# Quarter-head state products with state updates between them, in a two-layer decoder trunk on 8 cores

**Profile.** How to read it: one execution, slowest core, us unless ns; L and a number is a source line. 1 busy time by engine, 2 the same in 40 slices (tenths; PEclk the granted TensorE clock), 3 DMA queues, 4 the chain that set the end, 5 groups by cost and what they waited for, 6 DMA issues and landing times.

```text
span 3950.2 us, 66011 instructions; the slowest of 8 cores (3934.6 to 3950.2 us)
## 1 busy us (share of the span) xinstructions
PE 3860.7 (98%) x23536; PEld 2165.7 (55%) x23536; DVE 1995.8 (51%) x3976; ACT 1141.3 (29%) x2141; POOL 313.7 (8%) x538
## 2 busy tenths in 40 slices
PE   7999989999999999999999999999999999999998
PEld 4666546555555666666654454545445566564443
DVE  3444566553455556543455654544435565435444
ACT  3121422145331223232332211334424221442112
POOL 0000011000000101000000001000000001000000
PEclk9999998999999999999999999999999999999999
DMA  7787677846744556767647346824565347232443
GB/s 152 155 155 124 89 105 127 189 89 146 148 81 74 96 99 132 129 109 116 116 85 77 49 97 146 147 57 97 154 130 93 70 81 138 55 65 59 92 93 81
DMA packets 169530, 423.84 MB, mean 107 GB/s; under 512 B 82592, under 2 KB 93600, under 8 KB 150816
## 3 DMA queue, kind: packets, MB, share of 16 engines
q0 software_dynamic: 78752, 305.43, 46.7%
q1 hardware_dynamic: 90464, 114.18, 10.6%
HBM read 696.26 MB, written 65.92 MB: 193 GB/s over the span
## 4 chain that ended last, share of the span: by engine, by line
PE 91%; DMA 5%; DVE 2%; issue 1%; ACT 1%; SPq 1%; DVEq 0%; POOL 0%; ACTq 0%; POOLq 0%
PE ps L711 44%; PE ps L724 22%; PE ps L935 6%; PE ps L783 5%; PE ps L960 3%; PE ps L772 2%; DMA Ud<-mt 1%; PE ps L882 1%; DMA mring<-ck 1%; PE ps L913 1%; DVE hF L1389 1%; DMA xT<-x 1%; PE ps L1023 1%; PE ps L990 1%; PE ps L697 1%
## 5 line engine op out<-in xcount | busy, mean ns | idle before, releaser
L711 PE MATMUL ps<-hF,fring 128*128 128x352 bf16 (+2 forms) x10240 | 1886.8, 343 | 16.2 <-DVE hF L1389 13.2
L711 PEld LDWEIGHTS ps<-hF,fring 128*128 128x128 bf16 x10240 | 996.9, 98 | 836.0 <-issue 40.8
L1425 DVE TENSOR_TENSOR gT<-sg,ps 128x512 bf16<-128x512 f32 (+2 forms) x640 | 379.0, 594 | 1279.0 <-PE ps L711 1131.9
L1408 DVE SCALAR_TENSOR_TENSOR xT<-ps,xT 128x384 f32<-128x384 f32 (+2 forms) x1440 | 842.7, 597 | 264.1 <-PE ps L724 115.4
L724 PE MATMUL ps<-gT,fring 128*128 128x512 bf16 (+2 forms) x5120 | 946.5, 343 | 8.4 <-DVE xT L1408 8.4
L1122 ACT ACTIVATE sg<-ps 128x512 f32<-128x512 f32 (+2 forms) x640 | 333.0, 522 | 1495.9 <-PE ps L711 1482.5
L724 PEld LDWEIGHTS ps<-gT,fring 128*128 128x128 bf16 x5120 | 499.0, 98 | 416.3 <-issue 17.0
L783 PE MATMUL ps<-mring,hM 128*128 128x512 bf16 (+1 forms) x1088 | 251.7, 384 | 6.2 <-DVE mt L1511 4.8
L935 PE MATMUL ps<-hM,mring 128*128 128x352 bf16 (+2 forms) x1280 | 233.2, 342 | 0.0
L1070 ACT ACT_TABLE_LOAD x165 | 211.7, 1283 | 3.0
L935 PEld LDWEIGHTS ps<-hM,mring 128*128 128x128 bf16 x1280 | 125.2, 98 | 103.2
(11 more groups left out here) (144 smaller groups left out, 2172.0 us busy)
## 6 DMA issues: line engine op xcount, KB each, us to landing
fring<-w1a POOLq DMA_DIRECT2D x64, 512.0 KB, 7.0
fring<-w3a POOLq DMA_DIRECT2D x64, 512.0 KB, 10.2
fring<-w2a POOLq DMA_DIRECT2D x64, 512.0 KB, 9.4
fring<-w1b POOLq DMA_DIRECT2D x64, 512.0 KB, 5.4
fring<-w3b POOLq DMA_DIRECT2D x64, 512.0 KB, 7.6
fring<-w2b POOLq DMA_DIRECT2D x64, 512.0 KB, 7.3
mring<-Td SPq DMA_DIRECT2D x26, 1024.0 KB, 7.2
mring<-w_in POOLq DMA_DIRECT2D x24, 1024.0 KB, 14.5
```

The lines of the kernel that those rows point to most:

```text
L711: q = mm(PF[key][:, 0:w], lhsT=self.wk(dd)[:, k, c0:c0 + 128], rhs=hF[:, k, o:o + w], start=(k == 0), stop=(k == 7))
L1408: q = stt(out=xT[:, dc, x0:x0 + w], in0=P[key][:, 0:w], scalar=scale, in1=xT[:, dc, x0:x0 + w], op0=ALU.mult, op1=ALU.add)
L1425: tt_(out=self.gT[:, fc, o:o + w], in0=self.sg[n % 2][:, 0:w], in1=PF[key][:, 0:w], op=ALU.mult).then_inc(*T.up("gT", (s, g, fc, t), frees ...
```

**Starting point.**

| what | value |
|---|---|
| time, median of 3 runs | 4306.0 us (3961.91 to 4426.77) |
| the profiled execution's own time | 3951.72 us |
| span of the profiled execution, slowest core | 3950.2 us (the eight: 3934.6 to 3950.2) |
| TensorE matmul busy | 3860.7 us, 98% |
| mean granted TensorE clock, by core | 0.985 to 0.987 |
| VectorE / ScalarE busy | 1995.8 us / 1141.3 us |
| state products, all 128 of them (L882) | 45.8 us busy |
| TensorE waits that a semaphore ended | 13.2 us for the FFN norm on VectorE, 20.8 us for norm squares on ScalarE, 9.9 us for DMA, the rest in small pieces |

**Computes.**

```python
    def step(s, inp):
        qc, kc, vc = inp
        scores = jnp.einsum('bhid,bhjd->bhij', qc, kc) * decay[None]
        o = (jnp.einsum('bhij,bhjv->bhiv', scores, vc)
             + jnp.einsum('bhid,bhdv->bhiv', qc, s) * q_dec[None, :, :, None])   # state products
        s = (s * chunk_dec[None, :, None, None]
             + jnp.einsum('bhjd,bhjv->bhdv', kc * k_dec[None, :, :, None], vc))  # state update
        return s, o
...
def trunk_layer(x, pos, conv_buf, ret_s, mem_k, mem_v, ...):
    x = x + 0.5 * swiglu(rmsnorm(x, g_ffn1), w1a, w3a, w2a)
    h = rmsnorm(x, g_mix)
    proj = h @ w_in
...
    conv_out, new_buf = conv_mixer(c_a, c_g, conv_buf, conv_w, conv_b, conv_ln_g, conv_ln_b)
    ret_out, new_s = retention_mixer(r_q, r_k, r_v, r_g, pos, ret_s, ret_gn_g)
    x = x + jnp.concatenate([conv_out, ret_out], axis=-1) @ w_out
    x = x + cross_attn(rmsnorm(x, g_ca), mem_k, mem_v, w_cq, w_co)
    x = x + 0.5 * swiglu(rmsnorm(x, g_ffn2), w1b, w3b, w2b)
    return x, new_buf, new_s
```

**Patch.** A state unit `ri` is now a quarter of a head (4 sequences), and the first four form head 0. After them, each of the other 12 quarters is followed by one unit of the state update (`rv0` or `rv1`). The last retention chunk (`r4`, chunk 8) comes after all of them, where it stood among the updates before. No product, addition or transfer is added or left out. All digits of `PLACES` are new.

```diff
     if X == "A":
+        state = [("ri", l, h, q) for h in range(4) for q in range(4)]
         rv = [(l, h, hf) for h in range(4) for hf in range(2)]
-        out += [("ri", l, 0), ("rv0",) + rv[0], ("ri", l, 1)]
-        tail = {1: ("ri", l, 2), 2: ("ri", l, 3), 3: ("r4", l, X, 8), 5: ("r4a", l, X, 8), 6: ("r4b", l, X, 8), 7: ("r5", l, X, 8)}
-        for n in range(8):
-            if n + 1 < 8:
-                out.append(("rv0",) + rv[n + 1])
-            if n in tail:
-                out.append(tail[n])
-            out.append(("rv1",) + rv[n])
+        turn = [("rv0",) + rv[0]]
+        for n in range(7):
+            turn += [("rv0",) + rv[n + 1], ("rv1",) + rv[n]]
+        turn.append(("rv1",) + rv[7])
+        out += state[:4]
+        for n in range(12):
+            out += [state[4 + n], turn[n]]
+        out += [("r4", l, X, 8), turn[12], ("r4a", l, X, 8), turn[13], ("r4b", l, X, 8), turn[14], turn[15], ("r5", l, X, 8)]
         out += conv_units(l, "S", 2)
...
-        def ri(i, l, h):
+        def ri(i, l, h, part):
             key = ("ri", l)
-            if h == 0:
+            if (h, part) == (0, 0):
                 pe.wait_ge(*PM.free(key, hold=True))
                 pe.wait_ge(*T.at("q32T", l))
             pe.wait_ge(*self.loaded(("S0", l, h)))
             S0 = self.s0(l, h)
-            for b in range(16):
+            for b in range(part * 4, part * 4 + 4):
                 q = mm(PM[key][:, h * 64 + 4 * b:h * 64 + 4 * b + 4], lhsT=S0[:, b, :], rhs=q32T[:, h * 64 + 4 * b:h * 64 + 4 * b + 4],
                        start=True, stop=True)
-            q.then_inc(*T.up("full", ("ri", l, h)))
-            if h == 3:
+            if part == 3:
+                q.then_inc(*T.up("full", ("ri", l, h)))
+            if (h, part) == (3, 3):
                 PM.drop(key)
```

More of the change, by code:

```diff
@@ L335 @@
 PLACES = (
[L336 to L348, removed]
+    "n62350ca5490007115g370i620",
+    "e31111120000020001010001000014000010100000110000000010000000100000000100010000020100000100101000100000020000000000000000"
+    "010000010000000001121104110010110000110111000000020002000100100000010000001100001101011002000000201001010000010100001001"
+    "01000000001000010100101001101010000010000101001101000000011106116",
+    "085020443021100000020305200101011446400000021218103500035010222000200027011012000010109820391010428400015221010201000001"
+    "510720411811d22200111000b07222102041140d3612052",
+    "521131001010010020212002001030100210000000103100000200100000101000100100020120010000003011011100100020210000101100101010"
+    "000200200030202200201013400001111000112132000000101030000300000110000000001211001101010111032000301211310030101104111001"
+    "01001102020010002100015000011100211001010104001011102100231106116",
+    "143213003001001101170001000100001111000110100101003100100000110100011151310000400011002016110010300000100301020028000000"
+    "00011020011401110011100111240500122121002201061",
+    "402302i3o10cb01",
+    "l110000000",
 )
```

**Estimate beforehand.** TensorE was taken to bound the kernel everywhere, busy 3860.7 of 3950.2 us. About 10 us of clock in layer 1 plus 2 us in layer 0 made 12 us, 0.3%: 4293 us from the 4306.0 us median, range 3925 to 4430 us.

**After the run.** Change in run time: -0.32%.

The changed kernel takes 3957.89 us (median of 20 runs, 3948.38 us the fastest) against 3969.34 us before (20 runs, 3961.31 us the fastest). The ratio is 0.9968, with a 95% interval of 0.9959 to 0.9976: 0.32% faster, 12.7 us on some 3966 us. The two medians are over all runs; the ratio leaves out runs in which the cores of a die had a lower granted clock.

The account below looks back on a forecast made before the run.

Parts of the forecast that it names:

- The main mechanism and the size: Layer 1's state products: FFN units placed between them give back about 10 of 13.2 us of lost clock.
- Its sum: Whole kernel: 12 us less, or 0.3%, giving 3940 us for an execution like the profiled one.
- Layer 0: Layer 0's state products: the updates' 512-column matmuls between the quarters may give back 2 us of a 15.4 us shortfall.
- the step that took 0.3% off the median of three runs: Whole kernel's time: 0.3% less than the 4306.0 us median of the three runs before is 4293 us.
- The other new places: Elsewhere in the kernel: they move the remaining 68 us of idle time by perhaps 15 us either way.
- The way to slower: Sample convolutions: states held longer make matrices late, 72 us if waited in full, 4384 us; slower by over 2%: 0.06.

**Why the prediction was right in its sum and wrong in its time.**

**The main cause.** The kernel became 12.7 us faster mainly because TensorE's granted clock hardly falls any more in the state products of layer 1. There, float32 matmuls of 4 columns ran with few others between them, and the clock went to 0.50 (1.2 of 2.4 GHz), so that the 140 us around them had 0.90 to 0.93, as 20 to 28 us at half clock give; now FFN units stand between pieces of 4 to 12 products, and the stretch is at 0.98 to 1.00 on all eight cores, which is worth 10.9 us. TensorE was busy all through this stretch before and after, so it is not a wait that went. With only layer 1's order and places changed the kernel took 0.9963 of before, and with only those put back 0.9998. With the quarters and updates of layer 1 kept but its FFN units moved behind the last product, the clock of the stretch was 0.89 to 0.90 on all cores: it is the FFN units between that hold it.

**The main mechanism and the size: right.** The prediction expected that FFN units between the products of layer 1 give back about 10 of 13.2 us of clock; 10.9 us were measured. Its sum was 12 us, or 0.3%; measured were 12.7 us, or 0.32%.

**Layer 0: the right size for a reason that the runs do not bear out.** The prediction expected 2 us there from the updates' 512-column matmuls between the quarters; 2.7 us were measured, and the clock still falls to 0.54 on the slowest core. But with quarters and update matmuls alone in layer 1 the clock was 0.89 to 0.90, against 0.90 to 0.93 before, so update matmuls gave nothing back there. The kernel before also had two update matmuls behind the second, the third and the fourth head of layer 0, and was at 0.50 there. What the traces show instead is that the clock comes back behind the first FFN unit, and that this unit now starts at 674.64 us and not at 686.11 us. That the hit on 2 us was luck is likely; no run tested layer 0's updates by themselves.

**The time: wrong, by the step that took 0.3% off the median of three runs.** "On the median of 4306.0 us, 0.3% less is 4293 us" was the step that failed: the base of the forecast, not the change. The measured time is 3957.89 us, 335 us below it. Over 20 runs the kernel before has a median of 3969.34 us, so 4293 us is not even on the faster side of it. The profile had said so: the profiled execution took 3951.72 us at a clock of 0.985 to 0.987 on all cores, and the fastest of the three runs took 3961.91 us. A prediction of 0.3% had to start from these, at 3940 to 3950 us, and not from the middle of three runs of which two were 9% and 12% above the third. Of the two the fastest timed run is the better base: 0.3% off it is 3950 us, and the changed kernel's fastest run took 3948.38 us. The profiled execution was 9.6 us shorter than the fastest of 20 timed runs, nearly as much as the whole effect. The range of 3925 to 4430 us held the time, but only since it took in that whole spread.

**The other new places: about nothing.** The prediction left 15 us either way for the idle time outside of the products. With layer 1 put back and all else changed, the kernel took 0.9998 of before (0.9987 to 1.001), so layer 0's 2.7 us and everything else add up to about 5 us at most. The two profiled executions alone would have misled here. Between 400 and 640 us the matmuls of the eight cores are busy for a mean of 229.8 us before and 221.5 us after, and the slowest spans are equal (3950.2 and 3951.1 us), as if 8 us were given back there. But the kernel with only layer 1 changed, which has the order of before up to that point, shows 219.8 us. So it is the profiled execution of before that differs: it took 3951.72 us, where the fastest of the 20 timed runs took 3961.31 us.

**The way to slower: not taken by the change.** The prediction's rival was that states held longer make the convolution matrices late. The slowest core of the changed kernel has no wait for them, where that of the kernel before waited 3.3 us. Such a wait appeared when 8 FFN units were moved forward from the sample convolution in layer 0: TensorE waited 16.4 us, more than the 12.8 us (85 x 0.151) that layer 0's clock still had to give back. That run took away the FFN work between the pieces of the convolution; whether longer holding alone would make the matrices late is not shown. The prediction's own figure for this rival also has a slip: 72 us more on the median is 4378 us, not 4384 us.

**The clock gate.** TensorE's records fill 10.00 of 10.00 us from 665 to 675 us in the kernel before, and the granted clock is 0.50 there. The Trainium skill, page "TensorE: Matmul & The Clock Gate", Part 1, says that a monitor sets the clock to one of two levels, 1.2 or 2.4 GHz, "based on how busy the PE has been recently". The two levels agree with this trace, where stretches stand at 0.50 and 1.00. If "busy" is read as the busy time of a profile, the sentence does not agree, since the clock fell with the engine at 10.00 of 10.00 us. The measurement decides: the busy time in a profile does not show the clock.

**What to carry to other kernels.**

Read the granted clock stage by stage, also where TensorE is busy all the time: float32 matmuls of 4 columns in long pieces stood at half clock here, and the bf16 matmuls right behind them were slower too. Try full-width matmuls between small pieces of such work (with pieces of 4 to 12 products the stretch kept 0.98 to 1.00 on every core, with pieces of 16 on half of them only), but see whose cover the moved matmuls were: in layer 0 the same step won 9 us of clock and lost 16 us in a DMA wait. And take the base of a forecast of under 1% from the fastest timed run, held against the clock and the time of the profiled execution, and not from the median of three runs that lie 12% apart.

**What the runs showed of the hardware that was not expected.**

Update matmuls (bf16, 512 columns) between the float32 products did not hold the clock: with them and no FFN unit among the products of layer 1 it was 0.50 for 20 us, with 41 and 36 matmul records in 10 us and TensorE busy for all of them. With FFN units of 16 matmuls between the pieces it was 0.98 to 1.00 over the 140 us. The clock also differs from core to core for the same program: with the 16 products of a head in one piece among FFN units, four cores had 0.95 in the stretch and the four others 0.98 or 0.99.
